# Two halves added on VectorE, then turned by transposes, in an eight-core transformer layer

**Profile.** The page is one execution under the profiler, slowest core; times in us unless marked ns, Lnnn a source line. Parts: engine busy times, 40 slices in busy tenths (PEclk is TensorE's granted clock), DMA queues, the critical chain, the costliest instruction groups (busy, mean ns, idle before and its releaser), DMA issues.

```text
span 631.0 us, 6357 instructions; the slowest of 8 cores (622.5 to 631.0 us)
## 1 busy us (share of the span) xinstructions
PE 563.1 (89%) x2530; PEld 299.2 (47%) x2530; DVE 172.3 (27%) x267; ACT 188.1 (30%) x312; POOL 56.8 (9%) x71
## 2 busy tenths in 40 slices
PE   2999999999999999999999999999996776777675
PEld 1776666766666666565743433343431221222121
DVE  2695466485524862134111000000000000000000
ACT  3845684756417662234120100101100000000000
POOL 3030030302301320012002000000000000000000
PEclk9999999999999999999868888888899999999999
DMA  8999999998687899999899999999999999999995
GB/s 242 312 339 339 332 311 333 329 326 263 205 269 246 269 319 316 341 321 333 279 316 335 327 349 342 344 325 324 341 342 339 333 336 334 340 338 338 341 334 196
DMA packets 29093, 198.71 MB, mean 315 GB/s; under 512 B 3288, under 2 KB 4184, under 8 KB 5768
## 3 DMA queue, kind: packets, MB, share of 16 engines
q1 hardware_dynamic: 27792, 195.38, 93.2%
q0 software_dynamic: 752, 2.27, 1.5%
q10 hardware_dynamic: 520, 0.66, 0.3%
HBM read 197.38 MB, written 0.92 MB: 314 GB/s over the span
## 4 chain that ended last, share of the span: by engine, by line
PE 67%; DMA 29%; SPq 1%; ACT 1%; DVE 1%; POOL 1%; issue 1%; DVEq 0%; ACTq 0%
PE acc L678 29%; DMA raw_R<-in_w_gate_up 16%; DMA raw_R<-in_w_down 11%; PE acc L666 10%; PE acc L668 9%; PE acc L667 9%; PE aux L691 3%; DMA raw_R<-in_w_in 2%; PE acc L691 2%; PE aux L702 1%; PE aux L745 1%; PE aux L762 1%; PE aux L770 1%; SPq L495 1%; PE aux L746 1%
## 5 line engine op out<-in xcount | busy, mean ns | idle before, releaser
L678 PE MATMUL acc<-raw_R,x2T 128*64 128x512 f32 x544 | 138.9, 658 | 20.1 <-DMA raw_R<-in_w_gate_up 20.1
L666 PE MATMUL acc<-w_hi,xT 128*128 128x512 f32 x256 | 107.1, 418 | 12.6 <-DVE xT L1188 12.6
L668 PE MATMUL acc<-w_hi,xT 128*128 128x512 f32 x256 | 102.0, 398 | 0.0
L667 PE MATMUL acc<-w_lo_R,xT 128*128 128x512 f32 x256 | 101.9, 398 | 0.0
L1507 DVE TENSOR_TENSOR w_lo_R<-raw_R,w_hi 128x1024 fp32r<-128x1024 f32 x63 | 80.2, 1285 | 77.9 <-ACT w_hi L1163 77.6
L678 PEld LDWEIGHTS acc<-raw_R,x2T 128*64 128x64 f32 x544 | 39.9, 148 | 107.7 <-issue 79.7
L1163 ACT ACTIVATE w_hi<-raw_R 128x1024 fp32r<-128x1024 f32 x63 | 64.5, 1049 | 13.0 <-DMA raw_R<-in_w_in 8.2
L666 PEld LDWEIGHTS acc<-w_hi,xT 128*128 128x128 f32 x256 | 49.2, 192 | 39.4 <-issue 26.7
L1478 DVE TENSOR_TENSOR hT<-gate,acc 128x256 f32<-128x256 f32 x11 | 4.6, 422 | 221.5 <-ACT gate L1137 221.5
L1132 ACT ACTIVATE accs<-acc,rs 128x512 f32<-128x512 f32 x22 | 15.1, 688 | 144.5 <-PE acc L678 144.5
L668 PEld LDWEIGHTS acc<-w_hi,xT 128*128 128x128 f32 x256 | 49.2, 192 | 11.3
(11 more groups left out here) (193 smaller groups left out, 415.6 us busy)
## 6 DMA issues: line engine op xcount, KB each, us to landing
raw_R<-in_w_gate_up SPq DMA_DIRECT2D x64, 1024.0 KB, 32.5
raw_R<-in_w_in SPq DMA_DIRECT2D x39, 1024.0 KB, 22.9
raw_R<-in_w_out SPq DMA_DIRECT2D x16, 1024.0 KB, 7.3
raw_X<-in_w_gate_up SPq DMA_DIRECT2D x16, 1024.0 KB, 32.3
raw_R<-in_w_down SPq DMA_DIRECT2D x15, 1024.0 KB, 33.6
raw_W<-in_w_gate_up SPq DMA_DIRECT2D x8, 1024.0 KB, 31.2
raw_R<-in_xk_w SPq DMA_DIRECT2D x4, 1024.0 KB, 6.3
raw_R<-in_xv_w SPq DMA_DIRECT2D x4, 1024.0 KB, 10.8
```

Source lines behind the costliest of these rows:

```text
L666: pe.matmul(to, x_h, hi[:, k, :], start=first, stop=False)
L667: pe.matmul(to, x_h, lo[:, k, :], start=False, stop=False)
L668: mm = pe.matmul(to, x_l, hi[:, k, :], start=False, stop=last)
L678: mm = pe.matmul(bank(g)[k * T:(k + 1) * T, :], stationary(g, tiles[n]), raw_of(c)[:, k, :], start=i == 0, stop=n >= len(tiles) - KT)
```

**Starting point.**

- median time: 627.43 us
- the profiled execution's own time: 632.87 us
- its span on the slowest core (core 5): 631.0 us
- spans of the eight cores: 622.5 to 631.0 us
- TensorE (PE) busy: 563.1 us (89%)
- VectorE (DVE) busy: 172.3 us (27%)
- ScalarE (ACT) busy: 188.1 us (30%)
- DMA: 198.71 MB, mean 315 GB/s
- chain that ended last: PE 67%, DMA 29%

**Task.**

```
h = rmsnorm(x, attn_norm)
q, k, v, xr, yr = split(h @ w_in)            # 1024 columns each
o = concat([subln(diff_attention(q, k, v, bias, lam)),
            rmsnorm(rg_lru(conv(xr)) * gelu(yr), rnn_out_norm)])
x = x + o @ w_out
m = rmsnorm(mem, mem_norm)
x = x + cross_attention(rmsnorm(x, xattn_norm) @ xq_w, m @ xk_w, m @ xv_w) @ xo_w
g, u = split(rmsnorm(x, ffn_norm) @ w_gate_up)   # 5632 columns each
x = x + (silu(g) * u) @ w_down
```

**Modification.** The bank of an own group that is turned one by one (q, yr, or, oa, xq, xo; 17 groups) is no longer copied whole. ScalarE copies and scales partitions 0 to 63 and signals `half_ready`; VectorE adds the other half from the bank, scaled, into `accs` and signals `acc_free`; TensorE turns the 64 x 512 sum by four transposes with a 64 x 64 identity (`turn_half`). The g, u and d groups keep the whole copy and the product with `two`. Beside it, where two chunks of a wide group stand next to each other, TensorE waits once, for both, ahead of the first (`IN_ONE`; not in xr0), and the load of `cols` is issued behind the first weight load.

```diff
@@ -288,6 +288,11 @@
 
 LO = S
 XW = LO + S
+IN_ONE = {}
+for _g in WIDE:
+    for _i in range(0, KC, 2):
+        _c, _d = AT[_g, _i], AT[_g, _i + 1]
+        IN_ONE |= {(_g, _c): 2} if _d == _c + 1 else {(_g, _c): 1, (_g, _d): 1}
 WIDE_AT = {c: n for n, c in enumerate(c for c, (g, _) in enumerate(ORDER) if g in WIDE)}
 
 
@@ -367,7 +372,7 @@
 
         acc_free = [sem(f"acc_free{i}") for i in range(6)]
         aux_done, aux_free = ([sem(f"{n}{i}") for i in range(2)] for n in ("aux_done", "aux_free"))
-        joined = sem("joined")
+        joined, half_ready = sem("joined"), sem("half_ready")
 
         cols_in, x_in, mem_in = sem("cols_in"), [sem(f"x_in{i}") for i in range(len(X_LOADS))], [sem(f"mem_in{i}") for i in range(2)]
         bias_src_in, small_in, gates_in = sem("bias_src_in"), sem("small_in"), sem("gates_in")
@@ -439,7 +444,6 @@
 
         @block.sync
         def _(sp):
-            sp.dma_start(cols[:, :], A["cols"]).then_inc(cols_in, 16)
             first_use = set()
 
             def open_slot(slot, before):
@@ -493,6 +497,8 @@
                       .then_inc(loaded[LOADED[c][0]], 16)
                 elif c in AFTER:
                     sp.dma_start(raw[slot].rearrange("p k n -> p (k n)"), A[weight][n]).then_inc(loaded[LOADED[c][0]], 16)
+                if c == 0:
+                    sp.dma_start(cols[:, :], A["cols"]).then_inc(cols_in, 16)
                 if c in X_LOADS:
                     a, b = X_LOADS[c]
                     sp.dma_start(srcT[:, a:b, :], A["x"][:, a:b, :]).then_inc(x_in[X_LOAD_OF[a // KT]], 16)
@@ -621,7 +627,7 @@
                     return hT[:, t, :]
                 return xo[:, t, :]
 
-            def needs(g, i):
+            def needs(g, i, c):
 
                 if i == 0:
                     for b, n in BANKS[g]:
@@ -629,8 +635,8 @@
                             pe.wait_ge(acc_free[b], n)
                 if g == "q0":
                     pe.wait_ge(x_own, i // (KC // 2) + 1)
-                if g == "xk":
-                    pe.wait_ge(mem_lo, KT * (i + 1))
+                if g == "xk" and (g, c) in IN_ONE:
+                    pe.wait_ge(mem_lo, KT * (i + IN_ONE[g, c]))
                 if g == "or0" and i == 0:
                     pe.wait_ge(r_ready, 1)
                 if g[0:2] == "oa" and i % 2 == 0:
@@ -648,11 +654,15 @@
 
             def ready(g, i, c, k):
 
-                if c in BY_TILE or k == 0:
-                    n = k + 1 if c in BY_TILE else KT
-                    if g == "xr0":
-                        pe.wait_ge(x_lo, KT * i + n)
-                    pe.wait_ge(lo_ready, KT * WIDE_AT[c] + n)
+                if c in BY_TILE:
+                    pe.wait_ge(x_lo, KT * i + k + 1)
+                    pe.wait_ge(lo_ready, KT * WIDE_AT[c] + k + 1)
+                elif k == 0 and g == "xr0":
+                    pe.wait_ge(x_lo, KT * (i + 1))
+                    pe.wait_ge(lo_ready, KT * (WIDE_AT[c] + 1))
+                elif k == 0 and (g, c) in IN_ONE:
+
+                    pe.wait_ge(lo_ready, KT * (WIDE_AT[c] + IN_ONE[g, c]))
 
             def wide(g, i, c):
                 hi, lo = w_hi[:, WIDE_AT[c] % RING], lo_of(c)
@@ -691,6 +701,12 @@
                     mm = pe.matmul(to[:, f * T:(f + 1) * T], accs[:, n, f * P:(f + 1) * P], two[:, :], start=True, stop=True)
                 return mm
 
+            def turn_half(to, n):
+
+                for f in range(4):
+                    mm = pe.transpose(to[:, f * T:(f + 1) * T], accs[0:T, n, f * P:(f + 1) * P], ident[0:T, 0:T])
+                return mm
+
             def staged_tok(g):
 
                 pe.wait_ge(acc_free[BANKS[g][1][0]], BANKS[g][1][1] + 1)
@@ -733,7 +749,10 @@
 
                     g = OF_STEP[key]
                     pe.wait_ge(acc_free[BANKS[g][0][0]], BANKS[g][0][1] + 1)
-                    mm = turn(to, key[1] if kind == "d" else STAGE.index(g) % 2)
+                    if kind == "d":
+                        mm = turn(to, key[1])
+                    else:
+                        mm = turn_half(to, STAGE.index(g) % 2)
                 if kind == "qss":
                     pe.wait_ge(q_squared, key[1] + 1)
                     for h in range(4):
@@ -837,7 +856,7 @@
             pe.wait_ge(const_ready, 2)
             pe.wait_ge(joins_ready, 3)
             for c, (g, i) in enumerate(ORDER):
-                needs(g, i)
+                needs(g, i, c)
                 (wide if g in WIDE else own)(g, i, c).then_inc(w_used, 1)
                 for at, key in STEPS:
                     if at == c:
@@ -909,7 +928,7 @@
                 n = STAGE.index(g)
                 if n >= 2:
                     read(STAGED[STAGE[n - 2]])
-                act.activation(accs[:, n % 2, :], bank(g)[:, :], ACT.Copy, scale=scale).then_inc(acc_free[BANKS[g][0][0]], 1)
+                act.activation(accs[0:T, n % 2, :], bank(g)[0:T, :], ACT.Copy, scale=scale).then_inc(half_ready, 1)
 
             def recurrent(c):
                 for i in range(2):
@@ -1074,13 +1093,13 @@
                         to_tok(f"xr{i}", "x")
                     if c == LAST[f"q{i}"] + LEAD:
                         act.wait_ge(own_ready, 1)
-                        to_accs(f"q{i}", dc(C_R2))
+                        to_accs(f"q{i}", dc(C_R2)[0:T])
                     if c == LAST[f"k{i}"] + LEAD:
                         to_tok(f"k{i}", "x")
                     if c == LAST[f"k{i}"] + LEAD + 1 + KEY_LAG[i]:
                         square_tok(f"k{i}")
                     if c == LAST[f"yr{i}"] + LEAD:
-                        to_accs(f"yr{i}", dc(C_R2))
+                        to_accs(f"yr{i}", dc(C_R2)[0:T])
                     if c == LAST[f"v{i}"] + LEAD:
                         if i == 0:
 
@@ -1118,7 +1137,7 @@
                         stream(4 + j)
                 if c == LAST["xq"] + LEAD:
                     act.wait_ge(rs_ready, FACTORS["x2"][2])
-                    to_accs("xq", factor("x2"))
+                    to_accs("xq", factor("x2")[0:T])
                 for j in range(PAIRS):
                     for e, g in enumerate((f"g{j}", f"u{j}")):
                         if c == max(LAST[g] + LEAD, SS3_C + 5):
@@ -1267,6 +1286,33 @@
                     dve.wait_ge(barred_ready, 1)
                     dve.tensor_tensor(bias[:, :, :], bias[:, :, :], barred[:, :].unsqueeze(1).broadcast_to([P, 4, S]), ALU.add)\
                        .then_inc(biased, 1)
+
+            def add_half(g, scale):
+
+                n = STAGE.index(g)
+                dve.wait_ge(half_ready, n + 1)
+                b, at = BANKS[g][0][0], accs[0:T, n % 2, :]
+                if scale is None:
+                    dve.tensor_tensor(at, acc[b][T:2 * T, :], at, ALU.add).then_inc(acc_free[b], 1)
+                else:
+                    dve.scalar_tensor_tensor(out=at, in0=acc[b][T:2 * T, :], scalar=scale, in1=at, op0=ALU.mult, op1=ALU.add)\
+                       .then_inc(acc_free[b], 1)
+
+            def own_halves(c):
+                for i in range(2):
+                    if c == LAST[f"q{i}"] + LEAD:
+                        add_half(f"q{i}", dc(C_R2)[0:T])
+                    if c == LAST[f"yr{i}"] + LEAD:
+                        add_half(f"yr{i}", dc(C_R2)[0:T])
+                for j in range(4):
+                    if c == LAST[f"or{j}"] + LEAD:
+                        add_half(f"or{j}", None)
+                    if c == LAST[f"oa{j}"] + LEAD:
+                        add_half(f"oa{j}", None)
+                    if c == X3_C[j] + 1:
+                        add_half(f"xo{j}", None)
+                if c == LAST["xq"] + LEAD:
+                    add_half("xq", factor("x2")[0:T])
 
             def norm_sums(name, n):
 
@@ -1439,6 +1485,7 @@
                    .then_inc(gained, 1)
 
             def steps(c):
+                own_halves(c)
                 setup(c)
                 recurrent(c)
                 heads(c)
```

**Predicted.** The prediction took TensorE to bound the kernel where the change acts. Only the 17 shorter turns counted in the sum, 627.4 - 7.1 = 620.3 us; it predicted 620.5 us, with a range of 616.5 to 627.0 us.

**After the run.** The kernel now needs 1.9% more time.

The changed kernel takes 638.74 us (median of 4 runs, 638.05 to 641.76) against 627.61 us of the kernel before on the same chip (4 runs, 627.03 to 673.16). The ratio is 1.019, with a 95% interval of 1.0149 to 1.0231: 11 to 12 us slower, where 7 us faster was forecast.

The account below looks back on a forecast made before the run.

Parts of the forecast that it names:

- The merged wait brings nothing: At the border of two wide chunks the next product starts 0.23 us after the last anyway, so no gain.
- the prediction's own first step: In the first half, weight buffers refill only after TensorE's use, so time it saves lets transfers go earlier and moves the end.
- TensorE paces the first half, the transfers the rest: TensorE busy 49.88 of 50 us from 150 us; DMA engines at 0.99 from 350 us; all 17 turns before 345 us.
- What a turn saves: In each of 17 turns, transposes save 52 ns on each of eight passes: 0.42 us a turn, 7.1 us in all.
- The additions of the halves on VectorE are not waited for: 17 additions of perhaps 0.65 us each; turns stand one to three chunks behind their group, so no wait was expected.
- The strongest rival of the prediction: Additions queue behind other VectorE work, 0.70 us a turn; TensorE waits for all 17, transposes save nothing: 639.3 us.
- The small load moved behind the first weights: At the kernel's start, issuing the small load after the first weights brings 0.4 us at most.

**Why the prediction was wrong.**

**The merged wait brings nothing: this is the step that failed, and it is the main cause of the measured outcome.** A wide chunk is a piece of weights that ScalarE and VectorE split into a high and a low part before TensorE uses it. The prediction looked at one border of two wide chunks, saw the next product start 0.23 us after the last, and concluded that one wait less changes nothing. That is true of the wait that is removed. But the change also raises the one that is kept: the first chunk of a pair waits for the low part of the second. The low parts are made just in time, in the order of the chunks, and that of the second is often still under way when the first could start. TensorE waited six times, 11.2 us in all, where it had waited for no low part before. With the kernel before given the merged wait alone, the time went from 628.3 to 644.0 us (ratio 1.0248, interval 1.0207 to 1.0289), with 9.4 us of such waits; with the changed kernel made to wait for each chunk again, it went to 623.3 us, 0.95% under the kernel before (ratio 0.9905, interval 0.9882 to 0.9928).

The trace of the kernel before had it, at the start of the four wide chunks (two pairs) whose middle border the prediction read (start us, us):

```profile
229.11 0.50 PE L666 MATMUL acc<-w_hi,xT 128*128 128x512 f32 x1
...
230.11 3.70 DVE L1507 TENSOR_TENSOR w_lo_R<-raw_R,w_hi 128x1024 fp32r<-128x1024 f32 x3
```

TensorE begins the first chunk of a pair at 229.11 us. The low part of the second is the first of the three pieces that VectorE makes from 230.11 us on, about 1.2 us each: it is there at about 231.3 us, so a wait for both would have held TensorE for over 2 us. With the merged wait it held it for 3.12 us at this place. At the border that the prediction read, where the second pair begins at 236.05 us, all three low parts had been made by 230.11 + 3.70 = 233.81 us, and a merged wait costs nothing.

**Why 11.2 us of waiting cost 15 us or more.** 638.7 - 623.3 = 15.4 us by the times, which come from different chips, and 18 us by the ratios to the kernel before, 1.0190 and 0.9905. Behind some of the waits TensorE's clock was down. A window of the changed kernel behind its longest wait, 3.12 us up to 240.08 us, with the granted clock in the third column from the end:

```profile
240.00:246.00 6.00, 5.92 (x18) 4.33 (x20) 2.90 (x3) 0.00 (x0) 0.00 (x0) 0.50 0.97 336
```

0.50 is the lower of TensorE's two levels, 1.2 GHz: the products there started 0.43 us apart instead of 0.23 us. From one turn at 233.78 us to the next at 252.62 us the changed kernel took 18.84 us, the kernel before 13.50 us for the same work with a turn 0.64 us longer; 18.84 - (13.50 - 0.64) = 5.98 us were lost, 3.12 of them waiting, 2.9 at the low clock. The Trainium skill ("TensorE: Matmul & The Clock Gate", Part 1, "What's actually happening") has it that "the default state is throttled, and activity releases the throttle". The trace agrees: the clock was down after an idle stretch of 3.12 us and went up again while products ran. Not every wait was followed by the low clock: behind the one of 1.87 us up to 212.78 us this core's clock was 1.00 from 212 to 218 us, while on core 1, behind the same wait of 1.87 us, it was 0.72 over the same stretch. How the loss reached the end is the prediction's own first step: idle or slow TensorE frees weight buffers later, the DMA engines fell to 0.71 between 200 and 250 us (0.90 before, 0.94 with a wait for each chunk), and from 350 us on they set the pace.

**TensorE paces the first half, the transfers the rest: right, but the border was put too late.** A turn transposes the sum of one group for TensorE's next product. The prediction counted all 17 turns before 345 us. From 250 to 300 us the DMA engines of the kernel before are already at 0.99, and nine of the turns come after 255 us. (From 300 to 350 us its slowest core showed 0.93, at a granted clock of 0.77.) With halves and transposes for the first eight groups alone, and a wait for each chunk, the kernel took 624.36 us (ratio 0.9926, interval 0.9901 to 0.9951), 4.7 of the 6.0 us that all seventeen bring; so of the TensorE time saved later most does not reach the end.

**What a turn saves: mis-sized.** The prediction kept eight passes and took 52 ns off each, from the difference of two load times, 0.42 us a turn. Measured: 1.03 to 0.39 us, 0.64 us saved (0.61 us a turn over a stretch of 13 turns). A float32 transpose is one record where a product is two, so a turn is four pieces of 98 ns. The trace of before had it: 40 transposes of `tok` with 40 records, and 17 turns plus 2 with 152 records for their 76 products. With the same 64-row operand turned by plain products, and a wait for each chunk, a turn took 1.03 us again and the kernel 631.6 us (one run), so it is the transpose that counts, not the smaller operand. The Trainium skill ("TensorE: Matmul & The Clock Gate", Terms, xbus) calls the transpose mode "4× faster for FP32". Here the whole turn, load and products, became 1.03 / 0.39 = 2.6 times as fast, and the measurement decides. The two errors ran against each other: 17 x 0.42 = 7.1 us was forecast for the halves and transposes, and 8 turns that count x 0.64 = 5.1 us, with 6.0 us measured for everything but the merged wait (4.4 us in a first pair of runs).

**The additions of the halves on VectorE are not waited for: right.** They take 0.69 us where 0.65 was guessed, and 0.75 us where they scale; no wait for them shows in any run. The strongest rival of the prediction had TensorE wait for all 17 additions and gave 639.3 us, and the kernel did take 638.7 us, but for another reason: in the kernel with all additions and a wait for each chunk, the loss is gone.

**The small load moved behind the first weights: nothing to be seen of it.** The first weight was converted at 7.29 instead of 8.79 us, but the first product started at 12.39 us, 12.33 us before, since it also needs the first piece of `x`. The prediction gave this 0.4 us at most. Over the eight cores the first product starts between 9.8 and 13.3 us before and between 7.8 and 12.6 us after, a scatter in which 0.4 us would not show, and no run has this change alone. The kernel with the moved load, the additions and turns by products was not faster than before, 631.6 us.

**What to carry to other kernels.**

A semaphore wait that is already met cost nothing that this trace shows (the next product began 0.23 us after the last, like any other); taking it away by widening another can only bring time where that other one never ends later for it. So before two waits are merged, look at every place where the merged one stands, and ask of the later producer whether it is done when the earlier consumer could start, not of one border in the steady state. And count a saving on one engine only in the stretches in which that engine paces the rest: here eight of seventeen shorter turns brought most of the gain, and the other nine came where the DMA engines were already full.

**What the runs showed of the hardware that was not expected.**

A float32 transpose on TensorE went through in one record with a load of 138 ns; the same shapes as a product took two records with loads of 188 ns, so four of them took 0.39 us against 1.03 us. The height of the operand, 64 or 128 rows, changed neither the turn by products (1.03 us) nor ScalarE's copy (0.58 and 0.59 us for 512 elements a partition). And behind an idle stretch of only 3.12 us the granted clock was 0.50 from 240 to 246 us, which cost 2.9 us more, nearly as much as the wait itself; behind one of 1.87 us it was down on one core (0.72 from 212 to 218 us) and at 1.00 on another.
